# Chunk products of retention and GLA as one 128x128 product with block-diagonal q and k

**Profiler page.** How to read it: one execution, slowest core, us unless ns; L and a number is a source line. 1 busy time by engine, 2 the same in 40 slices (tenths; PEclk the granted TensorE clock), 3 DMA queues, 4 the chain that set the end, 5 groups by cost and what they waited for, 6 DMA issues and landing times. The chain is left out here.

```text
span 1637.9 us, 24524 instructions
## 1 busy us (share of the span) xinstructions
PE 1503.1 (92%) x8135; PEld 1245.9 (76%) x8135; DVE 1054.2 (64%) x1642; ACT 864.5 (53%) x1194; POOL 380.4 (23%) x487
## 2 busy tenths in 40 slices
PE   6999999999999999999999928999999999999980
PEld 5888899988789998887899816666666666766650
DVE  5665445556546554664554466888888888788863
ACT  4634444364444435544443226777767677676652
POOL 1212123011121320211113030422323232223213
PEclk9999999999999999999999959999999999999995
DMA  6225333332334333423333638999999999999956
GB/s 229 78 81 183 107 116 116 116 133 103 130 110 140 131 104 106 142 81 125 108 116 118 263 123 306 359 366 369 381 380 381 360 375 365 362 378 369 377 158 241
DMA packets 72161, 351.63 MB, mean 215 GB/s; under 512 B 10721, under 2 KB 11378, under 8 KB 47346
## 3 DMA queue, kind: packets, MB, share of 16 engines
q1 hardware_dynamic: 57890, 310.38, 51.6%
q0 software_dynamic: 9824, 25.28, 6.7%
q10 hardware_dynamic: 4368, 14.94, 2.4%
HBM read 322.75 MB, written 28.65 MB: 215 GB/s over the span
## 5 line engine op out<-in xcount | busy, mean ns | idle before, releaser
L445 DVE TENSOR_TENSOR wlo<-est,whi 128x2048 fp32r<-128x2048 f32 x193 | 438.4, 2287 | 79.6 <-ACT whi L441 78.8
L441 ACT ACTIVATE whi<-est 128x2048 fp32r<-128x2048 f32 x193 | 365.8, 1914 | 101.4 <-PE ps L1794 100.8
L922 DVE TENSOR_TENSOR w<-stage,w 128x1024 fp32r<-128x1024 f32 x171 | 219.6, 1310 | 65.8 <-ACT w L640 63.7
L640 ACT ACTIVATE w<-stage 128x1024 fp32r<-128x1024 f32 x171 | 174.5, 1052 | 91.2 <-PE ps L1358 77.8
L1792 PE MATMUL ps<-whi,xT 128*96 128x512 f32 x512 | 205.5, 401 | 14.1 <-DVE xT L1739 14.0
L1356 PE MATMUL ps<-w,hT 128*128 128x384 f32 x576 | 200.8, 349 | 3.8 <-DVE w L922 3.8
L1794 PE MATMUL ps<-whi,xT 128*96 128x512 f32 x512 | 204.0, 398 | 0.0
L1793 PE MATMUL ps<-wlo,xT 128*96 128x512 f32 x512 | 203.1, 397 | 0.0
L1358 PE MATMUL ps<-w,hT 128*128 128x384 f32 x576 | 194.4, 338 | 0.0
L1357 PE MATMUL ps<-w,hT 128*128 128x384 f32 x576 | 194.2, 337 | 0.0
L1356 PE MATMUL ps<-hT,w 128*128 128x384 f32 x408 | 138.2, 339 | 3.6 <-DVE w L922 3.6
(11 more groups left out here) (231 smaller groups left out, 2709.8 us busy)
## 6 DMA issues: line engine op xcount, KB each, us to landing
est<-wexp SPq DMA_DIRECT2D x193, 1024.0 KB, 8.8
stage<-wmix SPq DMA_DIRECT2D x171, 512.0 KB, 3.6
H<-x_all SPq DMA_DIRECT2D x9, 512.0 KB, 7.8
XR<-x_all SPq DMA_DIRECT2D x9, 512.0 KB, 5.2
x_scratch<-XR ACTq DMA_DIRECT2D x9, 512.0 KB, 2.8
h_scratch<-H ACTq DMA_DIRECT2D x9, 512.0 KB, 2.8
cx<-x_scratch SPq DMA_DIRECT2D x9, 512.0 KB, 7.8
y_all<-co ACTq DMA_DIRECT2D x9, 512.0 KB, 7.2
```

The costliest lines, as they stand in the source:

```text
L441: act.activation(whi[q][:], est[q][:], ACT.Copy).then_inc(e_hi[q], 1)
L445: vec.tensor_tensor(wlo[q][:], est[q][:], whi[q][:].bitcast(F32), ALU.subtract).then_inc(e_lo[q], 1)
L640: act.activation(whl[w % 2][0][:, q * PIECE:(q + 1) * PIECE], stage[r % STAGE][:], ACT.Copy)\
L922: vec.tensor_tensor(whl[w % 2][1][o], stage[r % STAGE][:], whl[w % 2][0][o].bitcast(F32), ALU.subtract).then_inc(w_lo, 1)
```

**Old kernel.**

- time, median of three: 1625.74 us (1624.56 to 1637.62)
- span of the profiled execution: 1637.9 us
- time of that execution: 1637.62 us
- TensorE (PE) busy: 1503.1 us, 92%
- VectorE (DVE) busy: 1054.2 us, 64%
- ScalarE (ACT) busy: 864.5 us, 53%
- GpSimd (POOL) busy: 380.4 us, 23%
- mean granted TensorE clock: 0.966

**Reference program.**

```python
def _retention(q, k, v, g, pos, s0):          # q, k: (B, NC, 64, 4, 64)   v: (B, NC, 64, 4, 128)
    q = _rotary(q, pos)
    k = _rotary(k, pos) * (HEAD_K ** -0.5)
    scores = jnp.einsum("bclhk,bcmhk->bchlm", q, k) * dmat
    intra = jnp.einsum("bchlm,bcmhv->bclhv", scores, v)
    u = jnp.einsum("bclhk,bclhv->bchkv", k * k_dec, v)
    def step(s, u_c):
        return s * c_dec + u_c, s             # every chunk reads the state before it
    s_last, s_prev = lax.scan(step, s0, jnp.moveaxis(u, 1, 0))
    inter = jnp.einsum("bclhk,cbhkv->bclhv", q * q_dec, s_prev)
    o = intra + inter
...
def _gla(q, k, v, g, gate_logits, s0, g_norm):
    u = jnp.einsum("bclhk,bclhv->bchkv", k * jnp.exp(b_last[:, :, None] - b), v)
    a = jnp.exp(b_last)[..., None]
    def step(s, inp):
        a_c, u_c = inp
        s = a_c * s + u_c
        return s, s                           # every chunk reads its own state
    s_last, s_all = lax.scan(step, s0, (jnp.moveaxis(a, 1, 0), jnp.moveaxis(u, 1, 0)))
    o = jnp.einsum("bclhk,cbhkv->bclhv", q, s_all)
```

**Modification.** An item's k goes into a 128x128 operand in which each chunk has its own 64 columns, with zeros for the other chunk's rows; one product then gives both state updates, one on the lower and one on the upper 64 partitions. The same is done for q (and for k where the score is made), so that the transposed q has each chunk on its own 64 partitions, and one product with two states stacked on 128 partitions gives what both chunks read. For retention the last rotary addition on VectorE writes the two blocks, as two instructions. For GLA a new GpSimd instruction writes q through a mask, and VectorE multiplies k at full height through a mask. The state recurrences read and write across the halves of the partitions. The initial states come in two loads and the last ones go out in two stores.

```diff
-        S0 = at("S0", [HK, NHB, HV])
-        RAW = at("RAW", [HK, HEADS, HV])
+        S0 = at("S0", [P, NHB, HV])
+        RAW = at("RAW", [P, HEADS, HV])
...
-        SW = at("SW", [HK, 4, 2, HV])
+        SW = at("SW", [P, 4, HV])
...
-        qk = at("qk", [P, 2, 2 * HK])
+        qc = at("qc", [P, 2 * HK])
+        qk = at("qk", [P, 2, 2, 2, HK])
...
-        qkT = at("qkT", [HK, 4 * P])
+        qkT = at("qkT", [P, 4 * P])
...
+        def state_of(k):
+
+            h, j = k // TPS, k % TPS
+            if h < HEADS:
+                return S0[:, h, :] if j == 0 else SW[:, k % 4, :]
+            return (RAW[:, h - HEADS, :], SW[:, k % 4, :], S0[:, h, :])[j]
...
-                        act.activation(qT(k, 0, n), ps[0:HK, B_T, 0:n], ACT.Copy,
+                        o = (k % 2) * 2 * P if k < RET_ITEMS else (k % 4) * P
+                        act.activation(qkT[:, o:o + n], ps[:, B_T, 0:n], ACT.Copy,
                                        scale=1.0 if k < RET_ITEMS else HK ** -0.5).then_inc(qkT_cp, 1)
...
-                            for c in range(2):
-                                f = C_KDEC + c * HEADS + h
-                                ins = pool.tensor_tensor(kd[:, i % 2, c, :], qk[:, i % 2, HK:2 * HK],
-                                                         cst[:, f:f + 1].to_broadcast([P, HK]), ALU.mult)
-                            ins.then_inc(kd_done, 1)
+                            f = C_KDEC + h
+                            pool.tensor_tensor(kd[:, i % 2, :, :], qk[:, i % 2, 1, :, :],
+                                               cst[:, f:f + 1].unsqueeze(2).to_broadcast([P, 2, HK]), ALU.mult)\
+                                .then_inc(kd_done, 1)
                         else:
+                            pool.wait_ge(tr_u, s * ITEMS + (SEED + i - 1))
+                            pool.wait_ge(p_cp, tot(s, ITEMS, i + 1))
+                            pool.tensor_tensor(qk[:, i % 2, 0, :, :],
+                                               pS[:, i % 4, 0:HK].unsqueeze(1).to_broadcast([P, 2, HK]),
+                                               cst[:, C_IND:C_IND + 2].unsqueeze(2).to_broadcast([P, 2, HK]), ALU.mult)\
+                                .then_inc(q_apart, 1)
...
-                            vec.tensor_tensor(qk[:, i % 2, :], qk[:, i % 2, :], rt[:], ALU.add).then_inc(rot, 1)
+                            for c in range(2):
+                                r = slice(c * CHUNK, (c + 1) * CHUNK)
+                                ins = vec.tensor_tensor(qk[r, i % 2, :, c, :], qc[r].rearrange("p (x n) -> p x n", x=2),
+                                                        rt[r].rearrange("p (x n) -> p x n", x=2), ALU.add)
+                            ins.then_inc(rot, 1)
...
                             for c in range(2):
-                                r = slice(c * CHUNK, (c + 1) * CHUNK)
-                                ins = vec.tensor_tensor(kd[r, i % 2, c, :], pS[r, i % 4, HK:2 * HK],
-                                                        edec[r, j, hh:hh + HK], ALU.mult)
+                                ins = vec.scalar_tensor_tensor(kd[:, i % 2, 1 - c, :], pS[:, i % 4, HK:2 * HK],
+                                                               cst[:, C_IND + c:C_IND + c + 1], edec[:, j, hh:hh + HK],
+                                                               ALU.mult, ALU.mult)
                             ins.then_inc(kd_done, 1)
...
+                            mid = RAW[lo, h, :] if j == 0 else S[up]
+                            vec.wait_ge(vec_step, mark(vec.scalar_tensor_tensor(mid, S[lo], dec, ps[lo, B_U, 0:HV],
+                                                                                ALU.mult, ALU.add)))
                             if j == 0:
-
-                                nxt = SW[:, k % 4, 0, :]
-                                vec.wait_ge(vec_step, mark(vec.tensor_scalar(nxt, cur, keep[:], None, ALU.mult)))
-                                cur = nxt
+                                vec.wait_ge(vec_step, mark(vec.tensor_scalar(S[up], mid, keep[:], None, ALU.mult)))
+                            vec.scalar_tensor_tensor(after[lo], S[up], dec, ps[up, B_U, 0:HV], ALU.mult, ALU.add)\
+                               .then_inc(s_upd, 1)
...
+                        if k >= RET_ITEMS:
+                            pe.wait_ge(q_apart, s * (ITEMS - RET_ITEMS) + (SEED + k - RET_ITEMS + 1))
                         pe.wait_ge(qkT_cp, s * ITEMS + (SEED + k))
                         pe.wait_ge(s_upd, s * ITEMS + (SEED + k))
-                        for c in range(2):
-                            pe.matmul(ps[0:HK, B_U, c * HV:(c + 1) * HV], kd[:, k % 2, c, :], pS[:, k % 4, V],
-                                      start=True, stop=True)
+                        pe.matmul(ps[:, B_U, 0:HV], kd[:, k % 2, :, :].rearrange("p c k -> p (c k)"), pS[:, k % 4, V],
+                                  start=True, stop=True)
                         for x in range(2 if k < RET_ITEMS else 1):
-                            ins = pe.transpose(ps[0:HK, B_T, x * P:(x + 1) * P],
-                                               qk[:, k % 2, x * HK:(x + 1) * HK] if k < RET_ITEMS else pS[:, k % 4, 0:HK],
-                                               ident)
+                            ins = pe.transpose(ps[:, B_T, x * P:(x + 1) * P],
+                                               qk[:, k % 2, x, :, :].rearrange("p c k -> p (c k)"), ident)
                         ins.then_inc(tr_u, 1)
...
-                        pe.matmul(ps[:, B_S, 0:P], qT(k, P, 2 * P), qT(k, 0, P), start=True, stop=True).then_inc(score, 1)
+                        pe.matmul(ps[:, B_S, 0:P], qT(k, 1), qT(k), start=True, stop=True).then_inc(score, 1)
...
-                            ins = pe.matmul(ps[c * CHUNK:(c + 1) * CHUNK, B_O, 0:HV],
-                                            qT(k, c * CHUNK, (c + 1) * CHUNK), st, start=True, stop=True)
-                        ins.then_inc(o_mm, 1)
+                        pe.matmul(ps[:, B_O, 0:HV], qT(k), state_of(k), start=True, stop=True).then_inc(o_mm, 1)
```

More of the change, by code:

```diff
@@ L84 @@
 C_KDEC = C_LOW + 128
-C_QDEC = C_KDEC + 2 * HEADS
+C_QDEC = C_KDEC + HEADS
 C_IND = C_QDEC + HEADS
@@ L111, in shape_constants @@
             same, np.exp(np.abs(idx[:, None] - idx[None, :]) * log_g[h]), 0) * HK ** -0.5
-        for k in range(2):
-            c[:, C_KDEC + k * HEADS + h] = np.exp((CHUNK - 1.0 - idx) * log_g[h]) * HK ** -0.5 * (r // CHUNK == k)
+        c[:, C_KDEC + h] = np.exp((CHUNK - 1.0 - idx) * log_g[h]) * HK ** -0.5
         c[:, C_QDEC + h] = np.exp((idx + 1.0) * log_g[h])
@@ L214, in build @@
         rb = at("rb", [EXPERTS + GROUPS, 1])
-        S0 = at("S0", [HK, NHB, HV])
-        RAW = at("RAW", [HK, HEADS, HV])
+        S0 = at("S0", [P, NHB, HV])
+        RAW = at("RAW", [P, HEADS, HV])
         sw_at = place[0]
-        SW = at("SW", [HK, 4, 2, HV])
+        SW = at("SW", [P, 4, HV])
         sw_end = place[0]
+        held = at("held", [HK, HV])
         keep = at("keep", [HK, 1])
         pS = at("pS", [P, 4, HW])
-        qk = at("qk", [P, 2, 2 * HK])
+        qc = at("qc", [P, 2 * HK])
+        qk = at("qk", [P, 2, 2, 2, HK])
         rt = at("rt", [P, 2 * HK])
@@ L250, in build @@
         ga = edec
-        aT = at("aT", [HK, HEADS, 2 * TPS])
+        aT = at("aT", [P, HEADS, TPS])
         ssq = at("ssq", [P, 8])
@@ L338, in build @@
         glr_cp = sem("glr_cp")
+        q_apart = sem("q_apart")
         gate_mm = sem("gate_mm")
@@ L505, in call_of, with qT @@
             return t0 // TPS if t0 < TILES - TPS else t0 - (TILES - TPS) + SUPER - 1
-        def qT(k, c0, c1):
-            o = (k % 2) * 2 * P if k < RET_ITEMS else (k % 4) * P
-            return qkT[:, o + c0:o + c1]
+        def qT(k, x=0):
+            o = ((k % 2) * 2 + x) * P if k < RET_ITEMS else (k % 4) * P
+            return qkT[:, o:o + P]
+        def state_of(k):
[3 more added lines that the diff above has]
+            return (RAW[:, h - HEADS, :], SW[:, k % 4, :], S0[:, h, :])[j]
         def used(s, w):
@@ L536, in _ @@
                 sp.dma_start(stage[r][:], wmix[r]).then_inc(w_in[r], 16)
-            for dst_, src_ in ((S0[:], states), (gk2s[:], gk2), (ggla[:], g_gla.partition_broadcast(P)),
+            for dst_, src_ in ((S0[0:HK, 0:HEADS, :], states[:, 0:HEADS]), (S0[HK:P, HEADS:NHB, :], states[:, HEADS:NHB]),
+                               (gk2s[:], gk2), (ggla[:], g_gla.partition_broadcast(P)),
                                (gffn[:], g_ffn.partition_broadcast(P)), (rb[:], b_router),
@@ L570, in _ @@
             sp.wait_ge(s_upd, SUPER * ITEMS + SEED)
-            sp.dma_start(fin_out, S0[:]).then_inc(fin_st, 16)
-            sp.wait_ge(fin_st, 16)
+            sp.dma_start(fin_out[:, 0:HEADS], S0[0:HK, 0:HEADS, :]).then_inc(fin_st, 16)
+            sp.dma_start(fin_out[:, HEADS:NHB], S0[HK:P, HEADS:NHB, :]).then_inc(fin_st, 16)
+            sp.wait_ge(fin_st, 32)
```

(57 more changed lines are left out.)

**Forecast.** The prediction took TensorE's stream to bound the item loops. Gains of 0.05 us per retention item and 0.07 per GLA item, over 36 each, gave 1.8 + 2.5 = about 4 us: 1621.5 us, between 1613 and 1629.

**Outcome.** Run time went down by 3.9%.

The kernel takes 1564.52 us at the median (1562.63 to 1569.81), against 1626.63 us before. The ratio is 0.961, with a 95% interval from 0.959 to 0.964. That is 62 us faster, where 4 us were forecast.

What follows compares the result with a forecast made beforehand.

Steps and rivals of the forecast that it cites:

- TensorE's stream bounds the item loops: In the item loops, TensorE was claimed to be the bound: busy 160.52 of 162.00 us from 28 to 190 us.
- one full product costs 0.42 us: Price read from retention's score times v, a full 128x128 product; used for the merged updates (0.58 to 0.42) and reads (0.36 to 0.42).
- rows are free and columns are not: Small products: the score, with half the rows, takes the same 0.42 us, so only columns of weights were said to cost.
- most of what fewer products promise was already overlapped: Eight instructions an item become six, but retention was to gain only 0.05 us an item and GLA 0.07.
- the two 64x64 state reads were already cheaper than a full product: Retention's state reads start together and take 0.36 us; one full product was to take 0.42, 0.06 more.
- the added work of VectorE and GpSimd fits into the next projection: Added VectorE and GpSimd instructions in retention and GLA were to finish during the next item's projection, which TensorE runs first.
- the 16.5 us that were feared from it: Strongest slower case: TensorE waits 0.46 us for GpSimd's q multiply in all 36 GLA items, 1642 us; slower by over 1%: 0.06.

**Why the prediction was wrong.**

**The main cause.** The small products of before were dear first for their mixed shapes, and less for their number. Operands of 128x128, 128x64, 64x128 and 64x64 followed each other, and at each change of shape TensorE left a gap, and the next weight load began only with its own product. The change makes all small products of an item full, and so removes the changes. One product of 128x64 weights, put as an extra between full ones, cost 34.7 us over 72 items; a second one right behind it cost 13.8 us. One of 64 rows cost 38 us. Issuing the state update and the state read twice, full, so that there were as many products as before, cost 28 us and left the kernel at 1592.8 us, 35 us under the kernel before, which took 1627.8 us beside it. Hence of the 62 us gained, about 35 are due to the shapes at an equal number of products, and some 28 to the products that went. The split is that of this one comparison, in which the doubled reads run one behind the other; the two 64x64 reads of before ran side by side.

The Trainium skill, in "TensorEngine Tiling (Array Packing)", section Tiling Modes, says under Key Properties: "Changing tiling mode (not just tile) drains the TensorE". The traces agree: a full product ahead of a half-shaped one lasts 0.31 to 0.32 us until the next start instead of 0.22, a gap of some 0.09 us.

**Point by point.**

- *That TensorE's stream bounds the item loops: right.* TensorE was busy 160.52 of 162.00 us between 28 and 190 us of the kernel before. What its stream saved came out at the end: the first product of the mixture started 62.6 us earlier, and the medians differ by 62.1.

- *That one full product costs 0.42 us: wrong, and the step that failed.* The prediction took this price from the score times v, which stood between a 64-row product and two 64x64 ones, so its 0.42 us held the cost of the changes of shape around it, for which the sum had no term. Between full products the same instructions take 0.22 us. With that price the two updates fall from 0.58 to 0.22, not to 0.42; the reads from 0.36 to 0.22, instead of rising to 0.42; the score and the score times v, counted as unchanged, fall from 0.42 to 0.22 each; the two transposes from 0.34 to 0.22, instead of rising to 0.39. That is 0.36 + 0.14 + 0.20 + 0.20 + 0.12 = 1.02 us of a retention item, where 0.05 were forecast, and most of the 1.15 us measured; another 0.10 is the time from the start of the projection's last matmul to that of the state update, 0.27 before and 0.17 after. From one state update to the next, a steady retention item went from 6.56 us (103.41 to 109.97) to 5.41 (80.52 to 85.93), a steady GLA item from 5.61 (134.39 to 140.00) to 4.83 (132.39 to 137.22):

```profile
109.97 0.65 PE L1448 MATMUL ps<-pS,kd 128*64 128x128 f32 x4
...
134.39 0.65 PE L1448 MATMUL ps<-pS,kd 128*64 128x128 f32 x4
...
140.00 0.65 PE L1448 MATMUL ps<-pS,kd 128*64 128x128 f32 x4
```
```profile
132.39 0.38 PE L1471 MATMUL ps<-pS,kd 128*128 128x128 f32 x2
...
137.22 0.38 PE L1471 MATMUL ps<-pS,kd 128*128 128x128 f32 x2
```

- *That rows are free and columns are not: wrong as it was read.* The score with 64 rows and the score times v with 128 both took 0.42 us, which looked like a price that does not depend on rows. Both were paying for a change of shape. Between full products, a stray product of 64 rows took 0.42 us and one of 64 columns 0.36, both more than a full one's 0.22.

- *That most of what fewer products promise was already overlapped: wrong.* Two more full products an item cost 28 us, 0.2 us each, nearly the 0.22 us that one takes from start to start.

- *That the two 64x64 state reads were already cheaper than a full product: wrong.* They do run side by side, but with the reads alone put back to 64x64 the kernel took 1590.07 us, 25.6 us more than with one full product.

- *That the added work of VectorE and GpSimd fits into the next projection: right but for a small part.* GpSimd's new multiply takes 435 ns and is not waited for, so the 16.5 us that were feared from it did not come. VectorE's busy time grew by 23.5 us, and TensorE now waits 6.5 us for VectorE in early items of each super-block. That is in the main because it arrives earlier: with one stray 64-column product more per item the same two waits were 2.4 us. If all items were steady, 36 x (1.15 + 0.78) = 69 us would be the gain. From the first state update of a super-block to its last, the gain was 18.3, 18.4 and 20.0 us, 57 in all, as the early items gain less and one of them got 0.6 us longer. The other 6 us of the 62.6 came outside these stretches and were not taken apart.

What would have shown it beforehand: the idle time of the loader, which loads TensorE's weights. In the kernel before it stood idle 18.0 us ahead of the state updates and 14.5 us ahead of the output's transpose, both put down to "issue", with nothing to wait for, while within a projection it started each load some 0.17 us ahead of its product.

What stays open: the state updates and the transposes of before both had 64 columns of weights, yet the loader stood idle 6.2 us ahead of the transposes too, 0.17 us for each item's pair of loads. Full transposes behind the stray 64-column product had the same 0.17 us ahead of them (12.3 us over 72 items), so the 64-column transposes stood apart from the updates just as full ones do. Why was not tried.

**What to carry to other kernels.**

Price a small product from one that stands among its like, not from one between other shapes; compare the start of its weight load with the start of its matmul, and look for loader idle time put down to "issue". Where TensorE bounds a loop that mixes shapes, padding small operands with zeros to the shape of the large ones can be faster, although it adds work: here 128x128 block-diagonal products replaced 64-wide ones, and even a product of unchanged size lost half of its time. Group what must stay small: with 64 columns, a second such product behind the first cost 13.8 us where the first cost 34.7. For 64 rows this was not run.

**What the runs showed of the hardware that was not expected.**

- A float32 product of 128x128 weights and 128 columns takes 0.22 us from start to start among its like, and so does one of 128x64 behind another of 128x64: half the columns bought nothing.
- A lone product of another shape between full ones takes 0.36 us (64 columns) or 0.42 us (64 rows), starts some 0.09 us late and makes the transposes behind it 0.05 to 0.06 us longer.
- The two 64x64 products on diagonal quarters of the array started within 0.01 us of each other in the kernel before and took 0.36 us for both, and between full products they still lost to one full product at 0.22 us.
